# Keys' transposes moved into the delta rule's head, feature weights loaded a stage early, first queries on a second queue, a third relu buffer

### What does this kernel compute?

```python
q, k, v, z_a, qi, ki, wi, qkv, z_g, a_g, b_g = split(rmsnorm(x) @ w_in)
# (A) sparse attention, in blocks of 128 queries
s   = einsum('thd,sd->ths', qi, ki) * 64 ** -0.5          # 16 indexer heads
sc  = einsum('ths,th->ts', relu(s), wi) * 16 ** -0.5      # causal
sel = top_k(sc, 256)                                      # per query
att = softmax(q @ k[sel] * 64 ** -0.5 + rel_bias) @ v[sel]  # 8 heads, 2 key heads
# (B) gated delta rule on silu(conv(qkv)), in chunks, 4 heads of 128
gdn = delta_rule(...)
y   = rmsnorm(x + concat(att * silu(z_a), rmsnorm(gdn) * silu(z_g)) @ w_out) * norm_final
```

### What was edited?

- **Keys.** `transpose_keys` and its stage are gone. The same twelve jobs stand in `delta_rule`: on PE and ACT ahead of their loops (on ACT ahead of the wait for the masks), on DVE behind `scalars(0)`. They use the six banks of `ps`, so that job m waits until DVE has done job m - 6. When `j` is 0, PE waits for the twelfth subtraction.
- **First weights.** `w_blk` and its semaphores are allocated in the scope around the first two stages, and the loads of its first two blocks are the last DMAs of SP in `project_tokens`. That scope has semaphores now, so its end clears them and has a barrier, right behind the end of `features_and_decode`.
- **First queries.** The eight loads of the queries of tiles 0 and 1 are issued by ACT, ahead of its first wait, instead of SP.
- **Sample's row and norm.** `mix_s` is no buffer of its own any more but two halves that lie in `mix` and `gdnT`, loaded by two DMAs. DVE waits for `fin` only in the first `scale_out`.
- **Relu.** Three `relu` buffers instead of two.

```diff
-def project_tokens(nc, d, keep, hT, h_small):
+def project_tokens(nc, d, keep, hT, h_small, first):
...
             load(NT, 0, NB)
+            for u in range(2):
+                c0 = C_QI + u * P
+                sp.dma_start(first["w_blk"][:, u, :, :], w[:, :, c0:c0 + P]).then_inc(first["fw_loaded"][u], 16)
...
-def transpose_keys(nc, keep):
...
-        w_blk = s.sb("w_blk", [P, 2, KB, P])
+        w_blk, fw_loaded = first["w_blk"], first["fw_loaded"]
...
-            load_w(0)
             for n in range(PAIRS):
...
-            load_w(1)
...
+        key_turned, key_high, key_low = (s.sem(n) for n in ("key_turned", "key_high", "key_low"))
+        key_jobs = [(c0, n) for n in range(4) for c0 in (T_K, T_K + DH, T_KI)]
...
+        def key_bank(m):
+            return ps[m % 2][:, m // 2 % 3, :]
...
+            def low_keys():
+                for m, (c0, n) in enumerate(key_jobs):
+                    dve.wait_ge(key_high, m + 1)
+                    dst = key_place(c0, n)[DH:P, :]
+                    dve.tensor_tensor(dst, key_bank(m)[DH:P, :], dst.bitcast(F32), ALU.subtract).then_inc(key_low, 1)
...
             scalars(0)
+            low_keys()
             for j in range(-1, NJ):
...
+            for m, (c0, n) in enumerate(key_jobs):
+                act.wait_ge(key_turned, m + 1)
+                act.activation(key_place(c0, n), key_bank(m), ACT.Copy).then_inc(key_high, 1)
             act.wait_ge(S["mask_step"], 3 + 4 * LEVELS - 1)
...
+            for m, (c0, n) in enumerate(key_jobs):
+                if m >= 6:
+                    pe.wait_ge(key_low, m - 5)
+                for i in range(4):
+                    for x in (0, DH):
+                        last = pe.matmul(key_bank(m)[x:x + DH, i * P:(i + 1) * P], keep["tok"][:, 4 * n + i, c0:c0 + DH],
+                                         keep["ident"][:, :], start=True, stop=True)
+                last.then_inc(key_turned, 1)
             for j in range(-1, NJ):
                 w = j % 2
+                if j == 0:
+                    pe.wait_ge(key_low, len(key_jobs))
...
+RELU_RING = 3
...
-        relu = [s.sb(f"relu{i}", [P, 1024]) for i in range(2)]
+        relu = [s.sb(f"relu{i}", [P, 1024]) for i in range(RELU_RING)]
...
-        mix_s = s.sb("mix_sample", [NB, D_MODEL])
+        mix_s = [mix[0:NB, :], gdnT[0:NB, :, :].rearrange("b r n -> b (r n)")]
...
-            load_q(0)
-            load_q(1)
-            sp.dma_start(mix_s[:, :], d["mix"][SEQ:SEQ + NB, :]).then_inc(S["gdn_loaded"], 16)
+            for c in range(2):
+                sp.dma_start(mix_s[c], d["mix"][SEQ:SEQ + NB, 512 * c:512 * c + 512]).then_inc(S["gdn_loaded"], 16)
...
-                if k >= 2:
-                    act.wait_ge(S["acc_done"], k - 1)
-                act.activation(relu[k % 2][:, 0:c1 - c0], ps_a[place["i", t, h, n] % 3][:, 0:c1 - c0],
+                if k >= RELU_RING:
+                    act.wait_ge(S["acc_done"], k - RELU_RING + 1)
+                act.activation(relu[k % RELU_RING][:, 0:c1 - c0], ps_a[place["i", t, h, n] % 3][:, 0:c1 - c0],
...
+            for t in range(2):
+                for part, src in enumerate(("featT", "feat_low")):
+                    for x in (0, DH):
+                        act.dma_start(q[t][x:x + DH, part, :, :].bitcast(F32),
+                                      d[src][F_Q:F_QI, t * P:(t + 1) * P].rearrange(
+                                          "(h d) t -> d h t", d=DH)).then_inc(q_loaded[t], 16)
             act.wait_ge(S["table_made"], 2 + BISECT + NT)
...
+                if p < 0:
+                    dve.wait_ge(S["fin_loaded"], 16)
...
-            dve.wait_ge(S["fin_loaded"], 16)
             for st in steps:
...
-                project_tokens(nc, d, keep, hT, h_small)
-                features_and_decode(nc, d, keep, hT, h_small)
+                first = {"w_blk": s2.sb("w_blk", [P, 2, KB, P]), "fw_loaded": [s2.sem(f"fw_loaded{u}") for u in range(2)]}
+                project_tokens(nc, d, keep, hT, h_small, first)
+                features_and_decode(nc, d, keep, hT, h_small, first)
...
-            transpose_keys(nc, keep)
             delta_rule(nc, d, keep)
```

More of the change, by code:

```diff
@@ L353, in __call__, with features_and_decode @@
         self.eng.wait_ge(self.sem, self.n)
-def features_and_decode(nc, d, keep, hT, h_small):
+def features_and_decode(nc, d, keep, hT, h_small, first):
     with ExitStack() as ctx:
@@ L462, in features_and_decode @@
         ps_b = [s.ps(f"ps_b{i}", [P, 512]) for i in range(2)]
-        fw_loaded = [s.sem(f"fw_loaded{u}") for u in range(2)]
         out_stored = [s.sem(f"out_stored{u}") for u in range(2)]
@@ L1635, in delta_rule, with key_place @@
         S = {n: s.sem("g_" + n) for n in names}
+        key_turned, key_high, key_low = (s.sem(n) for n in ("key_turned", "key_high", "key_low"))
+        key_jobs = [(c0, n) for n in range(4) for c0 in (T_K, T_K + DH, T_KI)]
         block = ctx.enter_context(nc.Block())
         NJ = NT // 2
+        def key_bank(m):
+            return ps[m % 2][:, m // 2 % 3, :]
+        def key_place(c0, n):
+            cols = slice(n * 512, (n + 1) * 512)
+            return keep["kidxT"][:, cols] if c0 == T_KI else keep["keyT"][:, (c0 - T_K) // DH, cols]
         SUBS = 4 * (LEVELS - 1)
@@ L2311, in _ @@
                         if b:
-                            sp.wait_ge(S["gdn_loaded"], 16 * (b + 1))
+                            sp.wait_ge(S["gdn_loaded"], 16 * (b + 2))
                         load_mix(b)
@@ L2422, in turn_mix @@
                 ps = take(("g", p, 0, 0))
-                pe.wait_ge(S["gdn_loaded"], 16 * (p + 2))
+                pe.wait_ge(S["gdn_loaded"], 16 * (p + 3))
                 if p < 0:
                     for b in range(KB):
-                        last = pe.transpose(ps[:, b * NB:(b + 1) * NB], mix_s[:, b * P:(b + 1) * P],
+                        last = pe.transpose(ps[:, b * NB:(b + 1) * NB], mix_s[b // 4][:, (b % 4) * P:(b % 4 + 1) * P],
                                             keep["ident"][0:NB, 0:NB])
@@ L2606, in weigh @@
                 dve.wait_ge(S["relu_done"], k + 1)
-                src = relu[k % 2][:, 0:c1 - c0]
+                src = relu[k % RELU_RING][:, 0:c1 - c0]
                 if h == 0:
```

### What did one profiled run look like?

How to read it: one execution, slowest core, us unless ns; L and a number is a source line. 1 busy time by engine, 2 the same in 40 slices (tenths; PEclk the granted TensorE clock), 3 DMA queues, 4 the chain that set the end, 5 groups by cost and what they waited for, 6 DMA issues and landing times. The chain is left out here.

```text
span 3397.4 us, 40584 instructions
## 1 busy us (share of the span) xinstructions
PE 2793.5 (82%) x15295; PEld 1864.8 (55%) x15295; DVE 1900.4 (56%) x3315; ACT 1251.4 (37%) x2102; POOL 422.7 (12%) x518
## 2 busy tenths in 40 slices
PE   6997999999998897777777848777787777877778
PEld 3443445654445555677777825455555554655555
DVE  3330111234555332656555448889887978979742
ACT  0000011221110001222222227676777675786763
POOL 0001000000003200223223321111000000000000
PEclk9998999999999898889999967888889888988889
DMA  3104222321121312111111066554334233321223
GB/s 98 58 34 115 94 93 87 106 75 56 56 82 43 103 38 76 38 32 32 32 32 32 26 145 171 154 130 124 101 92 106 56 84 91 85 55 56 84 66 109
DMA packets 259781, 267.14 MB, mean 79 GB/s; under 512 B 41071, under 2 KB 200495, under 8 KB 252418
## 3 DMA queue, kind: packets, MB, share of 16 engines
q1 hardware_dynamic: 247210, 238.87, 24.9%
q0 software_dynamic: 3840, 18.94, 1.8%
q10 hardware_dynamic: 8544, 6.83, 0.6%
HBM read 200.70 MB, written 63.98 MB: 78 GB/s over the span
## 5 line engine op out<-in xcount | busy, mean ns | idle before, releaser
L954 PE MATMUL ps_f<-hT,w_blk 128*128 128x512 f32 x1792 | 860.4, 615 | 19.9 <-DMA w_blk<-in_w_in 19.9
L954 PEld LDWEIGHTS ps_f<-hT,w_blk 128*128 128x128 f32 x1792 | 317.6, 193 | 302.5 <-issue 276.4
L2394 PE MATMUL ps_a<-kidxT,qi_tile 128*128 128x512 f32 (+3 forms) x1216 | 349.7, 429 | 133.7 <-DVE row_max L2689 77.9
L2505 ACT ACTIVATE relu<-ps_a 128x1024 f32<-128x1024 f32 (+5 forms) x352 | 276.5, 812 | 343.2 <-PE ps_a L2394 213.6
L2394 PEld LDWEIGHTS ps_a<-kidxT,qi_tile 128*128 128x128 f32 x1216 | 247.6, 220 | 216.3 <-DVE row_max L2689 96.4
L2612 DVE SCALAR_TENSOR_TENSOR score<-relu,val,score 128x1024 f32<-128x1024 f32 (+5 forms) x330 | 330.9, 1033 | 41.2 <-ACT relu L2505 33.1
L2417 PE MATMUL ps_a<-ident,logit 128*128 128x128 f32 x1088 | 167.4, 299 | 121.1 <-ACT relu L2505 56.5
L2408 PE MATMUL ps_a<-keyT,q_tile 128*128 128x512 f32 (+3 forms) x640 | 207.9, 455 | 59.5 <-ACT probT L2534 33.1
L2618 DVE TENSOR_SCALAR_CACHE_REDUCE hit_dve<-score,mids 128x384 bf16<-128x384 f32 (+6 forms) x182 | 255.2, 1402 | 0.3
L2514 ACT ACTIVATE hit_act<-score,mids 128x512 bf16<-128x512 f32 (+6 forms) x182 | 247.0, 1357 | 18.5 <-DVE half_delta L2663 17.5
L2689 DVE CUSTOM_DVE_ANT_0 logit<-ps_a,mask_bias 128x1024 f32<-128x1024 f32 (+7 forms) x192 | 170.9, 910 | 142.1 <-PE ps_a L2408 135.9
(11 more groups left out here) (445 smaller groups left out, 4237.5 us busy)
## 6 DMA issues: line engine op xcount, KB each, us to landing
w_out_blk<-in_w_out SPq DMA_DIRECT2D x272, 128.0 KB, 2.8
w_out_blk<-in_w_out SPq DMA_DIRECT2D x136, 256.0 KB, 3.0
featT<-out_stage SPq DMA_DIRECT2D x28, 1024.0 KB, 4.8
qi_tile<-featT SPq DMA_DIRECT2D x56, 256.0 KB, 4.8
qi_tile<-feat_low SPq DMA_DIRECT2D x56, 256.0 KB, 5.8
w_blk<-in_w_in SPq DMA_DIRECT2D x24, 512.0 KB, 5.3
feat_low<-raw SPq DMA_DIRECT2D x12, 1024.0 KB, 7.1
qkv_in<-featT SPq DMA_DIRECT2D x16, 768.0 KB, 7.8
```

The source lines that it names most:

```text
L954: last = pe.matmul(ps[:, n, :], w_blk[:, u, b, :], hT[:, b, cols(n)], start=(b == 0), stop=(b == KB - 1))
L2394: last = pe.matmul(ps[:, c - c0:e - c0], qi[:, part, h, :], keep["kidxT"][:, c:e], start=part == 0, stop=part == 1)
L2505: act.activation(relu[k % 2][:, 0:c1 - c0], ps_a[place["i", t, h, n] % 3][:, 0:c1 - c0], ACT.Relu).then_inc(S["relu_done"], 1)
```

### What were the times without the change?

| | us |
|---|---|
| time, median of 3 runs (lowest, highest) | 3401.65 (3400.82, 3401.86) |
| the profiled execution's own time | 3399.18 |
| its span, first to last instruction | 3397.4 |
| tokens' stage, to the first issue of the features' stage | 277.1 |
| features' stage, to the first key transpose | 1053.4 |
| keys' stage, to the first issue of the delta rule | 14.7 |
| delta rule, to the first issue of sparse attention | 631.2 |
| sparse attention, to the end | 1421.0 |
| busy in the whole span: PE, DVE, ACT | 2793.5, 1900.4, 1251.4 |

### Faster or slower?

New time over old: 0.9914, so faster.

The changed kernel takes 3376.98 us (median of 4, 3371.3 to 3380.07), the kernel before 3401.32 us beside it: a ratio of 0.9914, 95% interval 0.9898 to 0.9931. A second series on another chip gave 3380.48 against 3404.53, 0.9921 (0.9908 to 0.9934). The forecast was 3378.7. The profiled execution has a span of 3378.4 us, 19.0 under that of before; it is the slowest of its four, and the profiled one of before is faster than any of the runs beside it.

A forecast was written before the change was run, and what follows sets the result against it. Sparse attention was taken as bound by DVE and PE in turn with ACT between, the features' stage by PE. Terms 4.9 + 6.6 + 4.5 + 7 = 23.0 off 3401.65 gave 3378.7 us, range 3358 to 3394.

The forecast's parts named there:

- sum of 23.0: Whole kernel: A 4.9, B 6.6, C 4.5 and D 7 us off, giving 3378.7.
- A: Features' stage: first weights loaded in the tokens' stage let PE start with its stage, 4.9 us off.
- B: Delta rule's head: the keys' own stage goes, a barrier and a later chain come, 6.6 us off.
- C: Sparse attention's head: first queries on ACT's queue, norm's row not waited for, no added rate; 4.5 us off.
- D: Sparse attention: a third relu buffer stops late relus holding PE's queue and the output projection; 7 us off.
- upper end of B: Delta rule's head: if PE stays at 2.4 GHz and there is no barrier, 8.2 us off.
- A body that moves by more than its head: Delta rule: the prediction is wrong if the body shifts by more than its head does; no size given.
- landing of 0.8: Sparse attention's head: some 0.8 us for tile 3's first-half loads to land, from 2008.5 to 2009.3.
- Rival 1: Sparse attention's head: the second queue brings rate, C is 13.8, 32.3 us off in all, 3369.4; 13%.
- Rival 2: Sparse attention: all DVE waits for relu and projection go, D is 41.9, 57.9 us off in all, 3343.8; 8%.
- Rival 3: Gains given back: only A and B's low end stay, 7.6 us off, 3394.0 or somewhat less; 15%.
- Rival 4: Sparse attention: PE's mean clock falls from 0.86 to 0.80, making the kernel slower, 3411.8; 4%.

The follow-up runs named there:

- e9: The changed kernel with the first feature weights loaded in the features' stage again, as before; 3396.46 us, 0.9969 to the kernel before.
- e2: The kernel before with only the keys' transposes moved to the delta rule's head; 3411.96 us, 1.0008 to the kernel before.
- e8: The changed kernel with sparse attention's first loads all on SP's queue in order of need; 3373.97 us, 0.9904 to the kernel before.
- e6: The changed kernel with the burst of 64 one-column decode products cut into eight, each behind two feature products; 3373.93 us, 0.9904 to the kernel before.
- e11: The changed kernel with both the one-column burst cut into eight and sparse attention's first loads in order of need; 3366.34 us, 0.9879 to the kernel before.
- e10: The kernel before with early first feature weights and moved keys' transposes, sparse attention as before; 3396.73 us, 0.9970 to the kernel before.

### Why the prediction held, and where its steps did not

**The time and the sum.** 3378.7 against 3376.98 and 3380.48. The sum of 23.0 has 19.0 to stand against in the traces: A came 4.7 short, B 1.2 and C 1.3 short, D 3.0 over. That the time came out within 2 us is in part luck: D covers some of A, and the medians differ by 24, 5 more than the two profiled executions, for reasons that no term of the sum holds.

**A failed against the execution that it was read from.** The step was "in the features' stage PE is busy 1017.79 of 1053.40 us at a granted clock of 0.98, so whatever lets PE start earlier is won in full". PE did start 0.05 after its stage, and 0.2 of the 4.9 were left at the end. A busy PE is not at a fixed rate: 0.98 is a mean, and the missing 0.02, some 20 us of the stage, lie in a few stretches whose cost is not the same in every execution. Six traces with A and the burst whole have a stage of 1045.0 to 1045.8, five without it 1045.9 twice and 1050.4 to 1051.2 three times. So A is worth 0.3 or about 5 there, according to the form that the kernel before takes; its profiled execution had the short one, and the step took that one execution's stage for the kernel's. What e9 shows beyond these 5 are 9 in the delta rule, where A changes not one instruction.

**B held, and what stands behind it did not.** The removed stage, the barrier (0.38 against 0.45), the stop of PE behind DVE's queue and the shifted decays came within about a microsecond. Three late jobs ran at 1.70 and one at 1.09 where I took two and none: that is most of the 1.0 by which the decays were late. The upper end of B was added wrongly: with the same give-back of 0.2 it is 6.8 later and 7.9 off, not 6.5 and 8.2; the forecast does not use it. "All engines of the stage hang on this chain, so its whole body moves" is the weak step: in the changed kernel the body moved as one piece (617.9 from the decays on, 618.1 before), in e2 it grew by 16.5. A body that moves by more than its head was named as a sign of being wrong; it came with B alone, and not in the changed kernel.

**C held.** No rate is gained (238 against 233 GB/s), tile 3's first product waits for its loads, DVE takes it up 3.9 earlier within the stage; 4.5 was forecast, and 3.2 is left at the second step. That product came 0.6 later than counted, 33.5 after the stage's start instead of 32.9; the landing of 0.8 in that count had no row behind it. Rival 1, that the second queue brings rate, is refuted. The second queue is not needed for the gain: e8 has one queue and gets more. Which part of C's gain comes from the queue and which from the norm's wait that was moved, no run separates.

**D held in its mechanism, and was sized too small.** 8.2 of the 8.8 that DVE waited for the projection went (I took 7); 4.2 of `logit`'s wait went, too, which had no term, and 2.9 came at relu: 9.5 together of the 10.0. Rival 2, the whole pipeline at 41.9, is refuted by the 10.0 and by DVE's wait for relu, which it had going and which is 36.0; ACT waits for PE instead, 46 us more.

**Rival 3** gave A as the one part sure to stay. Against the profiled execution of before it was the one that went.

**Rival 4**, slower by the clock of sparse attention, did not come: 0.86 before and 0.86 in the changed kernel.

```profile
1970.50:3378.40 1407.90, 1066.12 (x5800) 754.65 (x5800) 1112.93 (x2035) 950.43 (x1579) 131.54 (x206) 0.86 0.39 103
```

The clock was the right thing to fear in the wrong stage. By these steps A alone would have been forecast 5 us faster and B alone 7 us; by their ratios A alone is 0.19% slower, about 6 us, and B alone cannot be told from the kernel before (0.08% slower, with an interval that holds no change). The one trace of before cannot show why.

### What carries over to other kernels?

- A PE that is busy all the time can still be slow. Where the clock's mean is under 1.00, look for the stretch in which it falls; if a burst of narrow products lies there, put wide products between them (6.6 us of PE's time in e6 and in e11; their stages are 3.5 and 7.1 shorter).
- Two queues carried no more here than one (238 against 233 GB/s); put the loads in the order of need on one queue (6.6 us more in e8). Bytes that nobody wants yet, ahead of those that are waited for, are what to look for.
- Where a stage's length hangs on the clock, a gain ahead of it may not be carried through, and one trace may show a short form of the stage. Trace it twice, and compare stage by stage: totals of single edits did not add up here (0.9958 against 0.9914 and 0.9921).

### What did the runs show of the hardware that was not expected?

The delta body, the same instructions with the same data, took 589.2 to 589.7 us in eight traces, 587.9 in one and 596.8 to 606.3 in five, of kernels that differ outside it. The longer ones have a lower granted clock: 0.91 in e2 for 1500 to 1850, 0.96 in e10 and in the changed kernel. What decides the form is open. The body's start in the span alone does not: e2 and e10 start it within a microsecond of each other. It is not chance alone: the 11 runs of e2 lie within 3408 to 3416, and all six traces with A and B and DVE's head unmoved have 589.2 to 589.7. The Trainium skill, "TensorE: Matmul & The Clock Gate", section "What's actually happening", says that the window in which PE's activity is watched runs free and is not reset by a kernel's start, so that the point where the clock rises varies from run to run. The 18 us over which the runs of the kernel before spread would fit that, the 1.4 us of e11's four runs less so; no run here shows that it is the cause. To shift a body's start by a chosen delay, with nothing else changed, would have told more, and was not tried.
